# Weights of a hybrid decoder layer stored slab by slab in SBUF order

## What was changed

The host stores each slab as an array of its own, [partition, 16, columns], so that the bytes that one partition gets from a slab lie in one piece in memory. The transfers read these arrays; their destinations, their order, their waits and the matmuls are the same. Slabs of 384 columns fill their slot's partition in one piece; those of 256 columns (`kv2`, `x2`) still leave a gap after each 256 columns in SBUF. The key slabs `w_k` were stored in this way already.

```diff
+SLAB_ROWS = ("q", "v0", "v1", "x0", "x1", "bg0", "bg1", "ag0", "ag1", "au0", "au1", "av0", "av1")
...
-... din("w_in", [D, DIN]); din("w_k", [3, 128, 16, 128]); ...
+... din("w_in", [13, 128, 16, 384]); din("w_x2", [128, 16, 256]); din("w_k", [3, 128, 16, 128]); ...
-    din("w_mem_kv", [D, 1024]); din("w_out", [D, D]); ...
+    din("w_kv", [2, 128, 16, 384]); din("w_kv2", [128, 16, 256]); din("w_out", [4, 128, 16, 512]); ...
-    wview = {"in": dr["w_in"].rearrange("(k p) c -> p k c", p=128), "kv": dr["w_mem_kv"].rearrange("(k p) c -> p k c", p=128)}
-    wout_v = dr["w_out"].rearrange("(k p) c -> p k c", p=128)
+    wsrc = {name: dr["w_in"][i] for i, name in enumerate(SLAB_ROWS)}
+    wsrc.update({"x2": dr["w_x2"], "kv0": dr["w_kv"][0], "kv1": dr["w_kv"][1], "kv2": dr["w_kv2"]})
...
             def load(name):
-                src, c0, n, slot, before = SLABS[name]
+                _, _, n, slot, before = SLABS[name]
                 if before is not None:
                     pool.wait_ge(S[before[0]], at(*before))
-                pool.dma_start(out=W[slot][:, :, 0:n], in_=wview[src][:, :, c0:c0 + n]).then_inc(...)
+                pool.dma_start(out=W[slot][:, :, 0:n], in_=wsrc[name]).then_inc(...)
...
             def load_out(q):
-                pool.dma_start(out=wo[q][:], in_=wout_v[:, :, q * 512:(q + 1) * 512]).then_inc(...)
+                pool.dma_start(out=wo[q][:], in_=dr["w_out"][q]).then_inc(...)
...
+    laid = lambda a: np.ascontiguousarray(a.reshape(16, 128, a.shape[1]).transpose(1, 0, 2))
```

More of the change, by code:

```diff
@@ L100, in program @@
     din("s0", [16, 128, 576]); din("ckT", [16, 128, 1024]); din("cv", [16, 128, 1024])
-    din("normw", [128, 16]); din("memw", [128, 16]); din("w_in", [D, DIN]); din("w_k", [3, 128, 16, 128]); din("w_r", [128, 16, 32]); din("a_vnorm_w", [1, 768])
+    din("normw", [128, 16]); din("memw", [128, 16]); din("w_in", [13, 128, 16, 384]); din("w_x2", [128, 16, 256]); din("w_k", [3, 128, 16, 128]); din("w_r", [128, 16, 32]); din("a_vnorm_w", [1, 768])
     din("wsT", [128, 4, 128]); din("wsTs", [128, 4, 128]); din("biasT", [128, 6, 128]); din("biasS", [128, 6, 128])
     din("bwa", [128, 384]); din("b_onorm_w", [1, 192])
-    din("w_mem_kv", [D, 1024]); din("w_out", [D, D]); din("final_norm_w", [1, D])
+    din("w_kv", [2, 128, 16, 384]); din("w_kv2", [128, 16, 256]); din("w_out", [4, 128, 16, 512]); din("final_norm_w", [1, D])
     dout("yp", [1024, D]); dout("ys", [128, D]); dout("mkT", [512, 256]); dout("mv", [256, 512])
     dout("sp", [384, 192]); dout("ss", [16, 128, 576]); dout("cvs", [128, 768])
-    wview = {"in": dr["w_in"].rearrange("(k p) c -> p k c", p=128), "kv": dr["w_mem_kv"].rearrange("(k p) c -> p k c", p=128)}
-    wout_v = dr["w_out"].rearrange("(k p) c -> p k c", p=128)
+    wsrc = {name: dr["w_in"][i] for i, name in enumerate(SLAB_ROWS)}
+    wsrc.update({"x2": dr["w_x2"], "kv0": dr["w_kv"][0], "kv1": dr["w_kv"][1], "kv2": dr["w_kv2"]})
     TILES = [(dr["xpre"], t) for t in PRE_ROWS] + [(dr["xp"], t) for t in range(8)] + [(dr["xs"], 0)]
@@ L1414, in load @@
             def load(name):
-                src, c0, n, slot, before = SLABS[name]
+                _, _, n, slot, before = SLABS[name]
                 if before is not None:
                     pool.wait_ge(S[before[0]], at(*before))
-                pool.dma_start(out=W[slot][:, :, 0:n], in_=wview[src][:, :, c0:c0 + n]).then_inc(S[f"w{slot}"], up(f"w{slot}", name, by=16))
+                pool.dma_start(out=W[slot][:, :, 0:n], in_=wsrc[name]).then_inc(S[f"w{slot}"], up(f"w{slot}", name, by=16))
             def rows(i):
@@ L1614, in load_out @@
             def load_out(q):
-                pool.dma_start(out=wo[q][:], in_=wout_v[:, :, q * 512:(q + 1) * 512]).then_inc(S[f"wo{q}"], up(f"wo{q}", by=16))
+                pool.dma_start(out=wo[q][:], in_=dr["w_out"][q]).then_inc(S[f"wo{q}"], up(f"wo{q}", by=16))
             load_out(0)
@@ L1762 @@
     bwa[0, 16] = f(b_ba).reshape(384)[KPERM]
+    laid = lambda a: np.ascontiguousarray(a.reshape(16, 128, a.shape[1]).transpose(1, 0, 2))
+    w_kv, w_o = f(w_mem_kv).reshape(D, 1024), f(w_out).reshape(D, D)
     shared = {
         "normw": np.ascontiguousarray(f(norm_w).reshape(16, 128).T), "memw": np.ascontiguousarray(f(mem_norm_w).reshape(16, 128).T),
-        "w_in": w, "w_k": np.ascontiguousarray(w[:, C_BK:C_BK + 384].reshape(16, 128, 3, 128).transpose(2, 1, 0, 3)),
+        "w_in": np.stack([laid(w[:, SLABS[name][1]:SLABS[name][1] + 384]) for name in SLAB_ROWS]), "w_x2": laid(w[:, C_XQ + 768:C_XQ + 1024]),
+        "w_k": np.ascontiguousarray(w[:, C_BK:C_BK + 384].reshape(16, 128, 3, 128).transpose(2, 1, 0, 3)),
         "w_r": w_r, "a_vnorm_w": f(a_vnorm_w).reshape(1, 768), "wsT": wsT, "wsTs": wsTs,
@@ L1769 @@
         "b_onorm_w": f(b_onorm_w).reshape(1, 192),
-        "w_mem_kv": f(w_mem_kv).reshape(D, 1024), "w_out": f(w_out).reshape(D, D), "final_norm_w": f(final_norm_w).reshape(1, D),
+        "w_kv": np.stack([laid(w_kv[:, 0:384]), laid(w_kv[:, 384:768])]), "w_kv2": laid(w_kv[:, 768:1024]),
+        "w_out": np.stack([laid(w_o[:, q * 512:(q + 1) * 512]) for q in range(4)]), "final_norm_w": f(final_norm_w).reshape(1, D),
     }
```

## The program it belongs to

```python
h = rmsnorm(x, norm_w)
proj = h @ w_in                       # (2048, 5648)
a_u, a_v, a_g, b_q, b_k, b_v, b_r, b_g, x_q, x_g = split(proj)
a_vn = rmsnorm(a_v, a_vnorm_w)
a_o = spatial_gating(a_u, a_vn, a_ws, a_bs)          # chunks of 128
log_a = log_sigmoid(b_r @ b_wa + b_ba) / 16
o_b, s_new = gla(b_q, b_k, b_v, log_a, s0)           # linear attention with a state
o_b = rmsnorm(o_b, b_onorm_w)
mk, mv = split(rmsnorm(mem, mem_norm_w) @ w_mem_kv)  # prompt; the sample group has cached keys, values
o_x = memory_attention(x_q, mk, mv)
branches = concat(a_o * silu(a_g), o_b * silu(b_g), o_x * silu(x_g))
y = rmsnorm(x + branches @ w_out, final_norm_w)      # w_out (2048, 2048)
# outputs: y of prompt and sample, memory keys and values, both states, a_vn of the sample
```

## Baseline

| what | value |
|---|---|
| median of three runs | 741.11 us |
| profiled execution, its own time | 736.38 us |
| its span, slowest core (core 4) | 735.3 us |
| spans of the 8 cores | 719.8 to 735.3 us |
| PE / DVE / ACT / POOL busy on core 4 | 671.8 / 288.3 / 229.4 / 220.1 us |
| mean granted TensorE clock, core 4 | 0.973 |
| packets of q0 (GpSimd's transfers) | 48528, 44.17 MB, 43.9% of 16 engines |
| packets of q1 (SyncE's transfers) | 13504, 53.04 MB, 21.5% of 16 engines |

### Profiler output for the unedited kernel

One profiled execution on the slowest core, in us unless ns is written; L12 is line 12 of the kernel. 1 busy time (PEld: TensorE's weight loads), 2 busy tenths in 40 slices (PEclk: granted clock), 3 DMA queues, 4 the chain that ended last, 5 costly groups with the idle time before them and its releaser, 6 DMA issues.

```text
span 735.3 us, 12546 instructions; the slowest of 8 cores (719.8 to 735.3 us)
## 1 busy us (share of the span) xinstructions
PE 671.8 (91%) x4545; PEld 402.4 (55%) x4545; DVE 288.3 (39%) x509; ACT 229.4 (31%) x482; POOL 220.1 (30%) x292
## 2 busy tenths in 40 slices
PE   4988789999999999999779998699899999999995
PEld 2447455667665675656446665356565554444442
DVE  1577667721002024335323434333433554334334
ACT  2576655520132121111114433129621121121122
POOL 4734435300012028546334645143231110000001
PEclk8999899999999999999999999899999999999998
DMA  8975313998007989978593477699909922335432
GB/s 239 290 190 215 109 73 55 181 151 154 6 1 137 142 147 163 180 154 162 133 149 57 72 115 102 116 128 156 148 9 233 166 79 86 144 115 196 148 115 115
DMA packets 62092, 98.02 MB, mean 133 GB/s; under 512 B 2640, under 2 KB 47440, under 8 KB 57296
## 3 DMA queue, kind: packets, MB, share of 16 engines
q0 software_dynamic: 48528, 44.17, 43.9%
q1 hardware_dynamic: 13504, 53.04, 21.5%
HBM read 125.49 MB, written 15.89 MB: 192 GB/s over the span
## 4 chain that ended last, share of the span: by engine, by line
PE 62%; DMA 16%; ACT 6%; DVE 5%; issue 5%; POOL 4%; SPq 1%; DVEq 0%; ACTq 0%; POOLq 0%
PE P L339 20%; PE P L772 17%; PE P L345 12%; DMA ss<-S0f 8%; DMA ck<-ckT 2%; PE P L474 2%; DMA S0f<-s 2%; DMA xf<-xpre 2%; PE T L363 1%; DMA bias_s<-biasS 1%; PE P L521 1%; PE P L395 1%; PE P L755 1%; PE P L649 1%; POOL Sb L1540 1%
## 5 line engine op out<-in xcount | busy, mean ns | idle before, releaser
L339 PE MATMUL P<-hT,W 128*128 128x384 bf16 x1392 | 239.4, 329 | 4.1 <-ACT branchT L863 3.6
L339 PEld LDWEIGHTS P<-hT,W 128*128 128x128 bf16 x1392 | 136.7, 99 | 90.8 <-issue 8.7
L772 PE MATMUL P<-wo,branchT 128*128 128x512 bf16 x576 | 124.6, 379 | 0.0
L345 PE MATMUL P<-W,hT 128*128 128x384 bf16 x576 | 95.1, 326 | 0.0
L772 PEld LDWEIGHTS P<-wo,branchT 128*128 128x128 bf16 x576 | 56.3, 98 | 67.5
L345 PEld LDWEIGHTS P<-W,hT 128*128 128x128 bf16 x576 | 56.1, 98 | 36.3
L863 ACT ACTIVATE branchT<-P 128x384 bf16<-128x384 f32 x48 | 23.2, 491 | 107.3 <-PE P L339 103.1
L1381 DVE TENSOR_TENSOR ysl<-P,xres 128x512 f32<-128x512 f32 x36 | 24.9, 691 | 75.0 <-PE P L772 75.0
L1049 ACT ACTIVATE xres<-ysl 128x2048 f32<-128x2048 f32 x8 | 15.3, 1910 | 95.3 <-DVE ysl L1381 95.3
L1521 POOL TENSOR_SCALAR Vp<-vb,blockmask 128x768 bf16<-128x768 bf16 x16 | 38.4, 2397 | 6.0 <-PE P L610 6.0
L1418 POOL DMA_DIRECT2D W<-w_in x14 | 16.5, 1178 | 67.5 <-PE P L339 54.3
(11 more groups left out here) (191 smaller groups left out, 902.9 us busy)
## 6 DMA issues: line engine op xcount, KB each, us to landing
W<-w_in POOLq DMA_DIRECT2D x13, 1536.0 KB, 18.4
xf<-xpre SPq DMA_DIRECT2D x8, 1024.0 KB, 16.7
xf<-xp SPq DMA_DIRECT2D x8, 1024.0 KB, 4.9
wo<-w_out POOLq DMA_DIRECT2D x4, 2048.0 KB, 34.7
xres<-xp SPq DMA_DIRECT2D x8, 1024.0 KB, 5.7
yp<-ysl SPq DMA_DIRECT2D x8, 1024.0 KB, 4.3
S0f<-s SPq DMA_DIRECT2D x16, 288.0 KB, 6.1
ss<-S0f SPq DMA_DIRECT2D x16, 288.0 KB, 5.4
```

Of the source, the lines that this page charges most:

```text
L339: ins = pe.matmul(P[b][0:m, 0:n], lhsT=w[:, k, c0:c0 + m], rhs=act_T[:, k, t0:t0 + n], start=(k == 0), stop=(k == 15))
L345: ins = pe.matmul(P[b][:, 0:n], lhsT=act_T[:, k, t0:t0 + 128], rhs=w[:, k, c0:c0 + n], start=(k == 0), stop=(k == 15))
L772: ins = pe.matmul(P[b][:, 0:512], lhsT=branchT[:, k, t * 128:(t + 1) * 128], rhs=wo[q][:, k, :], start=(k == 0), stop=(k == 15))
```

## A guess before measuring

TensorE was taken as the bound, busy 671.8 of 735.3 us. Gains of 6.5, 1 and 0.5 us gave up to 8 us on core 4, cut to about 4 net: 741 - 4 = 737 us, range 730 to 743.

## Timing with the edit

Run time went up by 2.4%.

The kernel became slower: 760.97 us, the median of four runs (756.1 to 764.17), against 741.11 us for the kernel before beside it (740.76 to 744.81). The ratio is 1.0245, with a 95% interval of 1.0195 to 1.0295. The medians there count all runs, and the ratios leave out those in the chip's slower state, in which half of it shows a lower clock.

A forecast was written before the change was run, and what follows sets the result against it.

The forecast's parts named there:

- loading slabs faster is worth nothing by itself: Whole kernel: TensorE never waits for a weight slab, so faster slabs only give room to small transfers sharing the DMA engines.
- The keys of a sample sequence: Near 449 us on core 4: keys behind a slab land about 7 us earlier, removing TensorE's wait of 6.5 us.
- The sample states: Between 270 and 370 us: state transfers beside five slabs speed up, gaining 1 us of TensorE's 4.2 us cast waits.
- An issue costs GpSimd less: GpSimd's slab issues, 1.18 us each against 0.55 for a contiguous ck: gain of 0.5 us, as GpSimd is seldom last.
- The strongest way to the other side: Small state, key and value rows queue behind long packets; about ten state transfers 0.8 us later, ending near 749 us.

## Looking back

### Why the prediction was wrong

The forecast was a gain of about 4 us; the kernel lost about 20. The main cause is that the transfer of `bias_s` came late. It is a transfer of 384 KB on SyncE's queue, which the first mixing matmuls (those of head group A, ahead of the output projection) need at once through the buffer `vnb`, and slabs 2 and 3 of `w_out` are issued in the same microsecond on GpSimd's queue. Before, the slabs moved in packets of 1 KB written, and `bias_s` landed in 5.9 to 9.2 us; after, in packets of 16 KB, it landed in 15.9 to 27.4 us, and TensorE stood 8.1 to 19.5 us for it, 12.3 us on average over the cores, against 0 to 1.3 us before. With the two slabs held back until the biases had landed, packets as long as ever, the kernel took 745.76 us, 1.0046 of the kernel before beside it; with 16 unused columns between the pieces of `w_out`, so that the packet length went back and the place in memory hardly changed, 744.95 us (1.004); with `w_out` alone in the new layout, 755.96 us (1.0168); with the whole change 760.97 us (1.0245).

Why a long packet delays a small transfer can be read from the queues' shares between 553 and 575 us on core 0, after the change:

```profile
q0 software_dynamic: 171, 2.54, 67.4%
q1 hardware_dynamic: 449, 1.32, 25.7%
```

and in the kernel before, core 4, 549 to 558 us:

```profile
q1 hardware_dynamic: 503, 1.76, 68.0%
q0 software_dynamic: 115, 0.12, 10.3%
```

The figures are packets, megabytes and share of the 16 engines. The 2.54 MB after are 155 packets of 16 KB; the other 16 of the 171 carry almost nothing. So a packet of the slabs took 0.674 x 22 us x 16 engines / 155 = 1.53 us after, and 0.103 x 9 x 16 / 115 = 0.13 us before; a packet of SyncE's queue took 0.20 us (0.257 x 22 x 16 / 449).

The queues moved packet for packet while both were at work, with long packets (core 0 after, 560 to 570 us) and with short ones (core 4 before, 556 to 562 us):

```profile
q0 software_dynamic: 98, 1.61, 93.3%
q1 hardware_dynamic: 98, 0.30, 10.6%
```

```profile
q1 hardware_dynamic: 218, 1.57, 75.3%
q0 software_dynamic: 214, 0.22, 29.4%
```

`bias_s` has 128 rows, 8 for each of the 16 engines. If each row waits for one packet of the other queue, 8 x (1.53 - 0.13) = 11.2 us come on top of 8.2, which makes 19.4; measured are 21.0 us. The shares tell the same without that assumption: packets of slabs held each engine for 0.674 x 22 = 14.8 us of the stretch after and for 0.103 x 9 = 0.9 us of the one before, 13.9 us more, and `bias_s` landed 12.8 us later. With pieces of 4 KB, on core 7 while `bias_s` was in flight, the slabs' row is

```profile
q0 software_dynamic: 214, 0.88, 40.0%
```

That is 0.400 x 14.6 x 16 / 214 = 0.44 us a packet, and the sum over 8 rows gives 8.2 + 2.5 = 10.7 us where 14.6 were measured. By the shares the slabs held an engine there for 5.8 us, 4.9 more than before, of a delay of 6.4. So 1.5 us stay unexplained on that core, and so does a part of the 27.4 us of core 2 with the change. An earlier start of the slabs is not the reason: their first packet came 4.9 us after the issue of `bias_s` on core 0 with the change, and 5.1 us after it on the slowest core of the kernel with 16 unused columns in `w_out`, where `bias_s` landed in 8.6 us.

The Trainium skill, "DMA: Bandwidth & Descriptors", section "Queues, rings and completion order", states that each DMA engine goes round its queues in turn and moves a whole packet of one before it switches to the next. By that rule a small transfer beside long packets is as slow as seen, and the trace agrees: 98 packets of each queue in the same 10 us. The same section gives about 9 to 17 descriptors as typical of such a packet. If each were one piece of 16 KB here, nine of them would hold an engine for 9 x 1.53 = 13.8 us, longer than the stretch of 10 us in which SyncE's queue moved as many packets as the slabs'. Here a turn goes by single pieces, and the measurement decides.

Point by point:

- "No wait for a weight slab stands among TensorE's waits, so loading slabs faster is worth nothing by itself." Right: slabs landed in 14.3 us in place of 18.4, and nothing was gained by that alone.
- The keys of a sample sequence, slow behind a slab, would come about 7 us earlier and a wait of 6.5 us on core 4 would go. Right in direction, too large in size: the longest landing on that core fell from 17.0 to 13.0 us and the wait to 2.5 us; over the eight cores the mean wait fell from 3.5 to 2.1 us, a gain of 1.4. In the experiments it was 2.4 to 2.9 us where the slabs of `w_in` had long packets and 3.1 to 4.3 us where they had short ones. The slab was estimated to land in 9 to 12 us and took 14.3.
- The sample states would gain 1 us. That gain did not come. TensorE's wait for the cast of a state was 2.0 us on average over the cores before and 3.2 us after, but also 2.8 us with every packet short and 3.3 us with `w_out` alone in the new layout, so no effect of the change shows in it. The transfers' median landing did fall, but the last stores run beside slab `au0` (a slab of `w_in`), and GpSimd waits for them before it copies the queries Qx. On core 1 GpSimd's wait for the stores grew from 4.9 us before to 8.7 us after:

```profile
POOL cv L1552 <- DMA ss<-S0f: 4.9, 1, 4.9
```

```profile
POOL cv L1554 <- DMA ss<-S0f: 8.7, 1, 8.7
```

  TensorE's wait for Qx rose from 1.6 to 4.3 us on average, 2.6 us, more than the keys gave back. With every packet short again it was 0.7 us, and with `w_out` alone in the new layout 0.9 us. By times alone this part is small: 1.004 with only the `w_out` packets short (interval 1.0005 to 1.0076) and 1.0008 with all of them short (0.9973 to 1.0044), and these intervals overlap. The stretch from the long run of projections near 125 us to the issue of `bias_s` took 417.7 us on average before and 421.1 us with the change, 418.0 us with every packet short and 420.7 us with `w_out` alone in the new layout, where only slabs 0 and 1 of `w_out` had long packets in it. One profiled execution of each does not separate these.
- An issue costs GpSimd less. Right: 0.56 us in place of 1.18 us; it was seldom last, and gave nothing that can be seen.
- The strongest way to the other side was long packets holding each DMA engine longer while small rows queue behind them, with 749 us. That was the mechanism, but it was placed at the sample states, keys and values, kept out of the sum, and sized at 8 us. The transfers beside slabs 2 and 3 of `w_out` were not looked at, and the faulty step is this: the sum had no term for the moment where a small transfer with TensorE close behind it is issued together with two slabs. That moment cost 12.8 us of landing and 2.4 us of slower matmuls on core 0. In the kernel before, the chain of waits of core 4 already went through `bias_s` for 8.2 us with no slack behind it.

That `bias_s` stood in the chain of the kernel before, with a wait of only 0.3 us behind it in the list of TensorE's waits, was the warning: it landed just in time, so every microsecond more on that transfer had to come out at the end. The slower first 120 us of core 0 are not shown to be part of the cause: the long run of projections that ends this stretch's chain starts at 121.5 to 129.0 us on the eight cores before, and at 122.1 to 131.2 us after (means 124.1 and 126.0), and the kernel with every packet short, as fast as the one before, has a mean of 126.1 us.

### What to carry to other kernels

Longer contiguous pieces make a bulk load faster, and make every small transfer beside it wait longer for its turn: here 1.53 us a packet against 0.13. Before lengthening the packets of a bulk load, list the small transfers of other queues that are in flight with it, and look in the chain of waits for those with no slack. Issue these first and the bulk load after they have landed, if it can wait, or keep its pieces short.

### What the runs showed of the hardware that was not expected

- Packets of 1, 4 and 16 KB written took 0.13, 0.44 and 1.53 us each, so a 16 times longer packet took about 12 times as long: the bulk load gains little (34.7 to 30.4 us for a `w_out` slab, 18.4 to 14.3 us for a `w_in` slab) while a small neighbour took 2.6 times as long (8.2 to 21.0 us).
- Unused columns between the pieces, 16 of each 528, were enough to bring the packets back to one for each piece.
- After the stop of 13.1 us on core 0, TensorE's granted clock was 0.50 of full speed, its lower level of 1.2 GHz, between 575 and 580 us, and 32 projection matmuls took 7.26 us in place of 5.20. Such a stop thus costs more than its own length. Over the eight cores with the change, after waits of 8.1 to 19.5 us, the 32 matmuls took 6.35 to 7.44 us. With pieces of 4 KB they took 6.30 to 7.20 us on the five cores with waits of 2.3 to 6.7 us, and 5.20 us on the three with waits of 1.0 to 2.0 us. The two levels, 1.2 GHz cold and 2.4 GHz warm, are those of the Trainium skill, "TensorE: Matmul & The Clock Gate", section "Part 1: The HAM clock gate (the "warmup" mystery)"; the rows agree.

```profile
575.00:580.00 5.00, 4.26 (x18) 2.09 (x19) 3.68 (x7) 0.00 (x0) 0.00 (x0) 0.50 1.04 259
```

The row is of the view of stretches on core 0 after the change: the stretch, its length, the busy time of PE, PEld, DVE, ACT and POOL, the granted clock, the share of the DMA engines and GB/s.
